# A weight stream of 2 MB transfers with 16 KB rows in place of 1 MB transfers with 8 KB rows

**Profile.** How to read it: one execution, slowest core, us unless ns; L and a number is a source line. 1 busy time by engine, 2 the same in 40 slices (tenths; PEclk the granted TensorE clock), 3 DMA queues, 4 the chain that set the end, 5 groups by cost and what they waited for, 6 DMA issues and landing times.

```text
span 801.1 us, 9439 instructions; the slowest of 8 cores (791.2 to 801.1 us)
## 1 busy us (share of the span) xinstructions
PE 571.0 (71%) x4069; PEld 346.8 (43%) x4069; DVE 332.0 (41%) x506; ACT 171.6 (21%) x233; POOL 78.7 (10%) x78
## 2 busy tenths in 40 slices
PE   1699999999999999999998755656543333222332
PEld 0577878866668777888773200002210000000000
DVE  5934572434635455754441100001237633344333
ACT  3533231341416343323331100000202000000001
POOL 1200000000000000000000000000033634233310
PEclk9999999888888889999997565555755555555555
DMA  8999999999999789899999999999999999999995
GB/s 255 342 326 339 340 343 334 335 333 335 344 346 336 258 285 307 281 335 341 345 337 335 332 349 341 328 343 344 343 333 333 344 345 345 318 344 341 338 328 183
DMA packets 36873, 261.67 MB, mean 327 GB/s; under 512 B 4208, under 2 KB 4340, under 8 KB 5472
## 3 DMA queue, kind: packets, MB, share of 16 engines
q1 hardware_dynamic: 26784, 191.77, 71.0%
q0 software_dynamic: 9568, 68.47, 25.2%
q10 hardware_dynamic: 480, 0.83, 0.4%
HBM read 260.79 MB, written 0.26 MB: 326 GB/s over the span
## 4 chain that ended last, share of the span: by engine, by line
PE 51%; DMA 38%; DVE 6%; issue 2%; POOL 1%; ACT 1%; SPq 0%; DVEq 0%; POOLq 0%
PE bank L358 26%; PE bank L399 12%; DMA ring_sb<-peer_u,expert_sb 11%; DMA ring_sb<-peer_v,expert_sb 9%; DMA ring_sb<-w_wo 7%; PE bank L375 7%; DMA ring_sb<-w_bn 3%; DMA ring_sb<-w_bs 3%; DMA ring_sb<-w_wqb 3%; DMA tok_sb<-x 1%; PE bank L438 1%; POOL ring_sb L768 1%; PE bank L469 1%; PE bank L737 1%; DVE mT_sb L1016 1%
## 5 line engine op out<-in xcount | busy, mean ns | idle before, releaser
L1039 DVE TENSOR_TENSOR ring_lo_sb<-ring_sb,w_hi_sb 128x2048 fp32r<-128x2048 f32 x44 | 100.7, 2289 | 133.2 <-ACT w_hi_sb L780 132.8
L737 PE MATMUL bank<-ring_sb,pick_sb 128*32 128x512 f32 x256 | 60.5, 1037 | 129.8 <-DMA ring_sb<-peer_v,expert_sb 105.8
L780 ACT ACTIVATE w_hi_sb<-ring_sb 128x2048 fp32r<-128x2048 f32 x44 | 84.1, 1911 | 173.9 <-DMA ring_sb<-w_x 43.4
L1425 DVE CUSTOM_DVE_ANT_0 ring_sb<-ring_sb,kT_sb 128x2048 f32<-128x2048 f32 x32 | 73.3, 2292 | 113.3 <-DMA ring_sb<-peer_u,expert_sb 113.1
L399 PE MATMUL bank<-ring_sb,late_sb 128*32 128x512 f32 (+1 forms) x512 | 79.7, 752 | 53.7 <-DMA ring_sb<-w_wo 18.7
L358 PEld LDWEIGHTS bank<-h_hi_sb,w_hi_sb 128*128 128x128 f32 x576 | 74.4, 201 | 29.3 <-issue 23.9
L737 PEld LDWEIGHTS bank<-ring_sb,pick_sb 128*32 128x32 f32 x256 | 6.7, 139 | 183.6 <-DMA ring_sb<-peer_v,expert_sb 168.0
L358 PE MATMUL bank<-h_hi_sb,w_hi_sb 128*128 128x256 f32 x576 | 82.0, 298 | 0.2 <-ACT w_hi_sb L780 0.2
L358 PE MATMUL bank<-h_lo_sb,w_hi_sb 128*128 128x256 f32 x576 | 77.0, 288 | 0.0
L358 PE MATMUL bank<-h_hi_sb,ring_lo_sb 128*128 128x256 f32 x576 | 76.8, 288 | 0.0
L358 PEld LDWEIGHTS bank<-h_lo_sb,w_hi_sb 128*128 128x128 f32 x576 | 73.9, 199 | 0.0
(11 more groups left out here) (242 smaller groups left out, 479.5 us busy)
## 6 DMA issues: line engine op xcount, KB each, us to landing
ring_sb<-w_mg SPq DMA_DIRECT2D x32, 1024.0 KB, 11.8
ring_sb<-w_q SPq DMA_DIRECT2D x16, 1024.0 KB, 12.0
ring_sb<-w_z SPq DMA_DIRECT2D x16, 1024.0 KB, 18.3
ring_sb<-w_x SPq DMA_DIRECT2D x16, 1024.0 KB, 11.6
ring_sb<-w_bn SPq DMA_DIRECT2D x16, 1024.0 KB, 18.2
ring_sb<-w_bs SPq DMA_DIRECT2D x16, 1024.0 KB, 26.0
ring_sb<-w_wo SPq DMA_DIRECT2D x16, 1024.0 KB, 26.5
ring_sb<-w_v SPq DMA_DIRECT2D x8, 1024.0 KB, 20.2
```

The source lines that it names most:

```text
L737: mm = pe.matmul(bank[0][j * OWN:(j + 1) * OWN, :], pick[:, (e % 4) * OWN:(e % 4 + 1) * OWN], slot_ap(n)[:, j * COLS:(j + 1) * COLS], star ...
L780: return act.activation(out, x, ACT.Copy)
L1039: v.tensor_tensor(lo_ap(n), slot_ap(n), hi_of(m).bitcast(F32), ALU.subtract).then_inc(lo_ready, 1)
L1425: v.tensor_tensor_reduce(out=slot_ap(n), in0=slot_ap(n), in1=h_rep, scale=1.0, scalar=0.0, op0=ALU.mult, op1=ALU.add, accum_out=dot[:, e:e ...
```

**Timings so far.**

- median of 3 runs: 802.86 us (801.55 to 813.63)
- the profiled execution, its time / span: 802.87 us / 801.1 us
- spans of the 8 cores: 791.2 to 801.1 us
- busy share: TensorE matmul / VectorE / ScalarE / GpSimd: 71% / 41% / 21% / 10%
- read from HBM by one core: 260.79 MB, 326 GB/s over the span
- queue of the stream / of the gathers, share of 16 engines: 71.0% / 25.2%
- chain of waits: TensorE / DMA / VectorE: 51% / 38% / 6%
- from issue to landing: w_mg, w_x / w_bn / w_bs, w_wo / gathers: 11.8, 11.6 / 18.2 / 26.0, 26.5 / 25.6, 25.0 us

**Task.**

```python
h = rmsnorm(x, attn_norm)
q, kv, nsa_g, z, xbc, dt, merge_g = split_columns(h @ w_in, IN_SIZES)
o_nsa = native_sparse_attention(q, kv, nsa_g, ...)
o_ssm = mamba2_mixer(z, xbc, dt, ...)
g = sigmoid(merge_g.reshape(B, S, 2, D) + gate_bias)
x = x + (g[:, :, 0] * (o_nsa @ w_branch_nsa) + g[:, :, 1] * (o_ssm @ w_branch_ssm)) @ w_out
# peer_ffn: 8 heads, top 16 of 128 x 128 experts each, per token
h = rmsnorm(x, ffn_norm)
experts, gate = top_k_of(h @ peer_w_q, sub_keys)
x = x + sum_k(gate * gelu(h . peer_u[experts]) * peer_v[experts])
return rmsnorm(x, final_norm)
```

**Patch.** Two pieces of one kind are laid side by side in HBM (`pairs`), so that a transfer brings 128 rows of 16 KB into two neighbouring slots. The ring has eight slots, four pairs, and one semaphore for each pair. SyncE issues a pair once both of its slots have been used. The order is made of pairs too: two heavy pieces, then an even number of light ones. The piece `small` (640 KB) goes to a buffer of its own (`vtok`) and no longer to a slot; pair k starts at piece 2k + 1. Gathers stay as they are, over eight slots.

```diff
-SLOTS = 9
+SLOTS = 8
...
         for n, piece in enumerate(heavy):
-            upto = (n + 1) * len(light) // len(heavy)
-            out += [piece] + light[taken:upto]
-            taken = upto
+            out.append(piece)
+            if n % 2 == 1:
+                upto = (n + 1) * len(light) // len(heavy) // 2 * 2
+                out += light[taken:upto]
+                taken = upto
...
         def slot_ap(n, width=PIECE):
-            at = (n % SLOTS) * PIECE
+            at = ((n - 1) % SLOTS) * PIECE
             return ring[:, at:at + width]
+
+        def wait_landed(eng, n):
+            pair = (n - 1) // 2
+            eng.wait_ge(landed[pair % (SLOTS // 2)], 16 * (pair // (SLOTS // 2) + 1))
...
-        landed = [sem(f"landed{k}") for k in range(SLOTS)]
+        landed = [sem(f"landed{k}") for k in range(SLOTS // 2)]
...
-            for n, (kind, i) in enumerate(STREAM):
-                if n >= SLOTS:
-                    sp.wait_ge(piece_used, n - SLOTS + 1)
-                width = KT * SMALL if kind == "small" else PIECE
-                sp.dma_start(slot_ap(n, width), a[kind][i]).then_inc(landed[n % SLOTS], 16)
+            sp.dma_start(vtok[:, 0:KT * SMALL], a["small"][0]).then_inc(ev("small_in"), 16)
+            for n in range(1, N_STREAM, 2):
+                kind, i = STREAM[n]
+                if n > SLOTS:
+                    sp.wait_ge(piece_used, n - SLOTS + 2)
+                sp.dma_start(slot_ap(n, 2 * PIECE), a[kind][i // 2]).then_inc(landed[(n - 1) // 2 % (SLOTS // 2)], 16)
...
             def use_piece(n):
-                pe.wait_ge(landed[n % SLOTS], 16 * (n // SLOTS + 1))
+                wait_landed(pe, n)
...
-                w = slot_ap(n)
-                use_piece(n)
+                w = vtok
+                pe.wait_ge(ev("small_in"), 16)
...
+def pairs(w):
+    return w.reshape(-1, 2, P, PIECE).transpose(0, 2, 1, 3).reshape(-1, P, 2 * PIECE)
...
+    shared = {n: pairs(w) if n in AT_KINDS and n != "small" else w for n, w in shared.items()}
```

More of the change, by code:

```diff
@@ L798, in split_hi @@
                 n = AT[HEAVY[m]]
-                act.wait_ge(landed[n % SLOTS], 16 * (n // SLOTS + 1))
+                wait_landed(act, n)
                 if m >= 2:
```

**Outcome.** The kernel now needs 4.7% more time.

The changed kernel takes 842.0 us (median of 4 runs, 839.9 to 851.5) against 802.8 us; the ratio is 1.047, with a 95% interval of 1.044 to 1.050. It is slower by some 38 us. The forecast was 807 us with a range of 785 to 817.

The account below looks back on a forecast made before the run. The prediction took the second half as bound by transfers. Lost run-ahead, gathers and heavy pairs were summed to 4 to 9 us more, longer rows gave 2.5 us back: net about 4, so 807 us, range 785 to 817.

Parts of the forecast that it names:

- Which stage sets the end: Second half: transfers bind; the end is set by the ring's lead at about 340 us and the rate after.
- The loss of run-ahead: From about 340 us: seven to eight pieces ahead instead of nine, costing 3 to 6 us.
- Two heavy pieces back to back: Pairs of heavy pieces leave split and read-out less room, but TensorE work hides them: 0 to 1 us more.
- The row of 16 KB: From 340 to 588 us: no proof of a cost per row; 1% of 248 us, 2.5 us back.
- The strongest other side: From 340 to 588 us: 16 KB rows reach 373 GB/s, total about 783 us; faster by over 2% had 0.17.
- The gathers: The 10 us pause while the second choice of experts holds VectorE is bridged by one slot fewer: up to 3 us more.

**Why the prediction was wrong.**

**Which stage sets the end: half right.** The prediction said that the second half is bound by transfers and that the end is set by how far the ring is ahead at about 340 us. The transfers are what counts, but over the whole stream: the kernel before had its DMA engines at a share of 1.00 from 30 to 240 us too, beside a TensorE that was busy 207.6 of 210 us. Two limits lay side by side there, and the prediction looked at one. What idles the DMA engines in that stage is nearly all added to the time. In the changed kernel they idle 48 us between 30 and 418 us where they idled 12, and move 293 GB/s there where they moved 327; the last heavy piece ends 50.8 us later, and about 10 us come back behind it.

**The loss of run-ahead: the step that failed.** It was put down as one to two pieces of 3.1 us, 3 to 6 us in all, once. For the ring's size that holds: with eight slots for nine and nothing else the kernel took 807.9 us, a ratio of 1.004. But asking by pairs isn't a smaller ring, it is a later request, and it comes back all along the heavy stage: at ten places between 30 and 354 us the share of the DMA engines falls to 0.66 or less, nine of them at the end of the work on a heavy pair. The main cause of the measured slowdown is that the ring is handled by pairs, in a ring of only four, of which some hold two heavy pieces: TensorE works on such a pair for 11.7 us or more (66.9 to 78.7 us in the trace after, at the full clock), neither slot is asked for again until the second piece is done, and the engines run dry (a share of 0.00 from 296 to 300 us, with no issue from 287.7 to 303.9 us). Besides, each heavy pair has to land whole before its first piece can be split. With the pairs undone, and the order and the eight slots kept, the kernel took 812.8 us; with the pairs kept and rows of 8 KB 841.9 us. That is about 28 of the 38 us; the order and the eight slots together have about 7, and the 3 us that are left are within the noise. Issue by pairs alone, with each piece awaited alone, took 824.1 us, so of the 28 us the late request has about 13 and the late landing about 15, give or take 7.

**Two heavy pieces back to back, "0 to 1 us": wrong as a part of the whole, not refuted alone.** The prediction asked only whether the split and the read-out have room. With the new order alone the kernel took 806.2 us, a ratio of 1.002 with an interval of 0.999 to 1.006, which leaves room for a loss of up to 5 us. In the changed kernel TensorE stood 1.8 us in all for the low part of a split. But the order sets what a pair costs: with the old order, where a pair mostly holds one heavy and one light piece, pairs took 814.8 us, about 8 us above eight single slots (807.9), and in the new order about 28 above (812.8 to 841.9). The two were priced one by one, and the some 20 us that they cost only together were left out. The order and the eight slots together (812.8 us, 1.009) cost a little more than 1.002 and 1.004, though the intervals leave room for a plain sum.

**The row of 16 KB: 2.5 us were taken as given back, and none came.** With the same pairs, rows of 8 KB gave a ratio of 1.044 and rows of 16 KB 1.047, within each other's intervals. The prediction was right that it saw no proof of a cost per row. A packet of the stream took 663 ns on average for 13.9 KB, and before 340 ns for 7.2 KB. The Trainium skill ("HBM Reference", Specifications (TRN2)) gives a core about 358 GB/s when both cores of its pair stream. The traces agree: no 20 us slice of the kernel before went above 349 GB/s, and no 21 us slice of the changed kernel, with its rows of 16 KB, above 346, though no run here had a core by itself.

**The strongest other side, 783 us by a rate that grows with the row: it fell.** It was drawn as a line through 8 KB rows and through what was taken for 4 KB rows at 7 to 11 us; but there a second queue had 22% of the engines' time, with 115 of the 362 packets and 0.22 of the 1.13 MB, so packets of other sizes were in the mean. By that line a packet of the stream, 13.9 KB on average, would have taken 605 ns (an estimate); it took 663. What rows of 4 KB alone move, no run shows. The page "DMA: Bandwidth & Descriptors" of the Trainium skill (Bandwidth) shows efficiency growing beyond 1 MB a transfer, 78% there and 97% at 16 MB, with one core alone. Here, with eight cores at work, 2 MB a transfer was no better than 1 MB (ratios 1.047 and 1.044).

**The gathers: small, as said, but the term isn't seen.** "Up to 3 us more" was taken for one slot fewer in the pause of the second choice. The DMA share from 588 to 795 us was 0.97 with nine slots, and 0.99 both in the changed kernel and with eight slots alone; the windows don't cover quite the same work, so the sign is open, but no loss shows.

Two sums of the prediction don't add up as written: its terms give 3 to 10 us more, not 4 to 9, and its 783 us would be 784 to 791 with that loss added. Neither bears on the miss. The range missed chiefly because the sum took the ring as a reserve that is spent once, and not as one on which heavy pairs draw again and again.

**What to carry to other kernels.**

A ring's reserve is its slots minus what one consumer holds at a time: ask how long the longest-held unit of release takes, and whether the requests still outstanding then cover it. Here the other three pairs, by estimate 18.5 us of transfers at 340 GB/s when all of them are still to come, stood against 11.7 to 16.3 us without a request. That would do only for an empty ring: at 287.7 us no more than about one pair was still to come (all had landed by about 295 us), and 16.3 us without a request left 8 us with nothing to move. Where, as here, the engines are busy nearly all the time at 8 KB rows, ask what a longer row or a larger transfer could still bring; here it brought nothing, and coarser release and landing cost 28 us. Keep requests at the grain at which slots come free, and don't put two slow pieces in one unit.

**What the runs showed of the hardware.**

After a stand-still TensorE's first matmuls can be slow. The changed kernel, two restarts at a heavy piece, sixteen matmuls each, with the idle time before in brackets:

```profile
66.94 2.14 PE L366 MATMUL bank<-h_hi_sb,w_hi_sb 128*128 128x256 f32 x16 [2.68 <-ACT w_hi_sb L788]
...
87.94 3.75 PE L366 MATMUL bank<-h_hi_sb,w_hi_sb 128*128 128x256 f32 x16 [5.69 <-ACT w_hi_sb L788]
```

The windows view has the clock beside it (the column before the DMA share):

```profile
90.00:92.00 2.00, 2.00 (x11) 2.00 (x11) 1.97 (x5) 0.00 (x0) 0.00 (x0) 0.50 0.98 320
...
95.00:100.00 5.00, 4.95 (x42) 4.74 (x40) 4.96 (x10) 1.86 (x2) 0.00 (x0) 1.00 0.98 338
```

The second group took 1.6 us longer. TensorE had stood for 5.7 us before it, and the granted clock was 0.50 from 90 to 92 us, the lower level of 1.2 GHz, and 1.00 again from 95 to 100 us, the full level of 2.4 GHz; during the first group, behind a stand of 2.7 us, it was 1.00. So this wait cost somewhat more than its own length. It isn't needed to explain the loss, since DMA idle time alone has nearly its size.

While the DMA engines were busy, the size of the transfer and of the row made no difference that these runs can tell: 326 to 342 GB/s with 2 MB and 16 KB, 322 to 341 with 1 MB and 8 KB under the same pairs.
